# Attention in a one-core trunk layer: probabilities turned by VectorE's 32x32 blocks and transfers, not by TensorE

**Profiler page.** One profiled execution on the slowest core, in us unless ns is written; L12 is line 12 of the kernel. 1 busy time (PEld: TensorE's weight loads), 2 busy tenths in 40 slices (PEclk: granted clock), 3 DMA queues, 4 the chain that ended last, 5 costly groups with the idle time before them and its releaser, 6 DMA issues.

```text
span 1789.3 us, 26607 instructions
## 1 busy us (share of the span) xinstructions
PE 1779.4 (99%) x9956; PEld 1499.2 (84%) x9956; DVE 969.1 (54%) x1407; ACT 633.9 (35%) x1002; POOL 89.3 (5%) x92
## 2 busy tenths in 40 slices
PE   9999999999999999999999999999999999999998
PEld 7888888888888888788988888888888888888887
DVE  6444443369999989623544455565334544444333
ACT  5222322244545444422333344443222332223221
POOL 2111100000000000000000000000000011111000
PEclk9999999999999999999999999999999999999999
DMA  5323323323344443233222322322332322233332
GB/s 173 105 94 100 100 94 105 105 94 97 95 106 100 102 104 92 84 106 103 86 71 71 104 72 93 94 93 71 97 103 94 95 94 94 94 101 99 106 105 71
DMA packets 84402, 172.98 MB, mean 97 GB/s; under 512 B 36800, under 2 KB 44224, under 8 KB 84336
## 3 DMA queue, kind: packets, MB, share of 16 engines
q1 hardware_dynamic: 76288, 162.83, 29.1%
q10 hardware_dynamic: 8048, 9.24, 2.4%
HBM read 166.21 MB, written 2.16 MB: 94 GB/s over the span
## 4 chain that ended last, share of the span: by engine, by line
PE 99%; DVE 0%; DMA 0%; issue 0%; SPq 0%; ACT 0%; DVEq 0%
PE G L583 50%; PE I L583 16%; PE G L650 13%; PE G L603 8%; PE I L1085 1%; PE I L1061 1%; PE G L908 1%; PE I L1051 1%; PE I L845 1%; PE I L710 1%; PE I L854 1%; PE I L831 1%; PE I L1021 0%; PE I L1025 0%; PE I L815 0%; PE I L836 0%
## 5 line engine op out<-in xcount | busy, mean ns | idle before, releaser
L1720 DVE TENSOR_TENSOR WL<-RAW,WH 128x1024 fp32r<-128x1024 f32 x296 | 372.2, 1261 | 287.9 <-ACT WH L1182 278.5
L1182 ACT CAST WH<-RAW 128x1024 fp32r<-128x1024 f32 x295 | 306.4, 1047 | 226.1 <-PE I L583 125.8
L583 PE MATMUL G<-UH,WH 128*128 128x512 f32 x664 | 164.3, 389 | 0.0
L583 PE MATMUL G<-UL,WH 128*128 128x512 f32 x664 | 164.0, 389 | 0.0
L583 PE MATMUL G<-UH,WL 128*128 128x512 f32 x664 | 164.0, 389 | 0.0
L583 PEld LDWEIGHTS G<-UL,WH 128*128 128x128 f32 x664 | 124.6, 188 | 25.9
L583 PEld LDWEIGHTS G<-UH,WL 128*128 128x128 f32 x664 | 124.6, 188 | 25.9
L583 PEld LDWEIGHTS G<-UH,WH 128*128 128x128 f32 x664 | 124.5, 188 | 25.8
L583 PE MATMUL G<-NH,WH 128*128 128x512 f32 x448 | 113.5, 395 | 0.0
L583 PE MATMUL G<-NL,WH 128*128 128x512 f32 x448 | 110.7, 389 | 0.0
L583 PE MATMUL G<-NH,WL 128*128 128x512 f32 x448 | 110.7, 389 | 0.0
(11 more groups left out here) (355 smaller groups left out, 2618.0 us busy)
## 6 DMA issues: line engine op xcount, KB each, us to landing
RAW<-in_slabs SPq DMA_DIRECT2D x296, 512.0 KB, 3.5
cum_rows<-kept_rows ACTq DMA_DIRECT2D x16, 256.0 KB, 7.0
SU<-y_turned SPq DMA_DIRECT2D x112, 32.0 KB, 2.7
bias<-in_rel ACTq DMA_DIRECT2D x16, 128.0 KB, 3.3
bias<-in_rel ACTq DMA_DIRECT2D x16, 112.0 KB, 2.8
h<-in_x SPq DMA_DIRECT2D x6, 256.0 KB, 5.9
out_y<-h SPq DMA_DIRECT2D x4, 256.0 KB, 2.5
h<-in_x ACTq DMA_DIRECT2D x2, 256.0 KB, 3.6
```

The costliest lines, as they stand in the source:

```text
L583: ins = mm(dst, slab(W, n)[:, (k - k0) * P:(k - k0 + 1) * P], R[:, k, :], start=begin and which == 0 and k == k0, stop=end and which == 2 ...
L1182: nc.scalar.copy(slab(WH, n), RAW[:, n.slot, :]).then_inc(split_hi, 1)
L1720: V.tensor_tensor(slab(WL, n), RAW[:, n.slot, :], slab(WH, n).bitcast(F32), ALU.subtract).then_inc(split_lo, 1)
```

**Timings so far.**

| what | value |
| --- | --- |
| time, median of 3 runs | 1791.07 us (1790.86 to 1791.34) |
| time of the profiled execution | 1791.04 us |
| its span | 1789.3 us |
| TensorE busy | 1779.4 us, 99% of the span |
| VectorE busy | 969.1 us, 54% |
| ScalarE busy | 633.9 us, 35% |
| granted TensorE clock, mean | 1.0 |
| 128x128 turns by TensorE (L1061) | 160, from 1056.7 to 1223.3 us |

**Computes.**

```python
def one_chunk(inp):
    c, qb = inp
    start = c * CHUNK
    kb = lax.dynamic_slice_in_dim(kp, start, band, axis=1)
    vb = lax.dynamic_slice_in_dim(vp, start, band, axis=1)
    valid = (start - pad + jnp.arange(band)) >= 0
    s = jnp.einsum('bthd,bshd->bhts', qb, kb).astype(F32) * scale + bias
    s = jnp.where(valid, s, -jnp.inf)
    p = jax.nn.softmax(s, axis=-1).astype(vb.dtype)
    return jnp.einsum('bhts,bshd->bthd', p, vb)
```

**Modification.** VectorE transposes each 32x32 block of a head's scaled probabilities into a new tile PB. Sixteen transfers for each head, each of 32 partitions by 320 floats, then carry the blocks across partitions back into PR, which holds them turned: eight issued by SyncE among the slab loads, eight by ScalarE's queue. The copies out of PSUM are gone. The product with V reads PR in strides, in six matmuls for each head where there were four, and stands behind all 18 pieces of its half. The slab splits on VectorE are reordered, the bias loads stand behind the transfers, and the score tiles have new places. The waits of TensorE for a slab are split in one for WH and a later one for WL.

```diff
@@ SyncE
+            def move_probs(q, f):
+                for e in range(2):
+                    sp.wait_ge(sems["att_blocks"], after("att_blocks", q, 2 * f + e))
+                    for b in (0, 1):
+                        for s in range(4):
+                            into, source = probs_piece(e, b, s)
+                            sp.dma_start(into, source).then_inc(probs_moved[e], 16)
+
+            loads(ahead + 6 * (NG - 2) + 1, N_ATT + 10)
+            for q in range(NQ):
+                n = N_ATT + 6 * (q + 1)
+                next_load(At(n + 4))
+                move_probs(q, 0)
+                for s in (5, 6, 7):
+                    next_load(At(n + s))
+                next_load(At(n + 8))
+                move_probs(q, 1)
+                next_load(At(n + 9))
+            loads(N_ATT + 6 * NQ + 10, N_SLABS)
@@ common
+        def probs_piece(e, b, q):
+            return (PR[32 * q:32 * q + 32, e, 320 * b:320 * b + 320], PB[32 * b:32 * b + 32, e, 320 * q:320 * q + 320])
@@ TensorE
-            def att_turn(q, f, e):
-                pe.wait_ge(sems["att_scaled"], 16 * (q + 1) + 8 * f + 4 * e + 4)
-                ins = turn_blocks(e, (0, 1, 3))
...
             def att_pv(q, f):
...
-                pe.wait_ge(sems["att_pt_a"], after("att_pt_a", q, 2 * f + 1))
-                pe.wait_ge(sems["att_pt_b"], after("att_pt_b", q, 3 * f + 2))
-                for b in range(TT):
+                for e in range(2):
+                    pe.wait_ge(probs_moved[e], 256 * (2 * q + f + 1))
+                for b, slots, to in ((0, slice(0, 5, 4), 256), (0, slice(3, 9, 5), 0), (1, slice(1, 6, 4), 256),
+                                     (1, slice(9, 10), 128), (2, slice(2, 7, 4), 256), (3, slice(7, 8), 384)):
                     for e in range(2):
-                        src = PT2[:, e, :] if b == 2 else PT[:, e, PT_OFF[b]:PT_OFF[b] + (TT - b) * P]
+                        src = PR[:, e, :].rearrange("p (b s c) -> p s b c", b=4, c=32)[:, slots]
+                        width = P * src.shape[1]
                         hd = 2 * f + e
-                        ins = mm(I01[half(e), b * P:T], AV[b // 2][:, b % 2, hd * CH:(hd + 1) * CH], src,
-                                 start=b == 0, stop=b == TT - 1)
+                        ins = mm(I01[half(e), to:to + width], AV[b // 2][:, b % 2, hd * CH:(hd + 1) * CH], src,
+                                 start=(b, to) == (0, 256), stop=b == 3, skip_group_check=True)
...
                     att_s(q, f)
-                    att_pieces(q + 1, k, k + 11)
-                    att_turn(q, f, 0)
-                    att_turn(q, f, 1)
-                    att_pieces(q + 1, k + 11, k + 14)
+                    att_pieces(q + 1, k, k + 18)
                     att_pv(q, f)
-                    att_pieces(q + 1, k + 14, k + 18)
@@ ScalarE
+            def move_probs(q, f):
+                for e in range(2):
+                    act.wait_ge(sems["att_blocks"], after("att_blocks", q, 2 * f + e))
+                    for b in (2, 3):
+                        for s in range(4):
+                            into, source = probs_piece(e, b, s)
+                            act.dma_start(into, source).then_inc(probs_moved[e], 16)
...
                     for e in range(2):
                         att_exp(q, f, e)
+                    att_ahead(q, 3 * f)
+                    move_probs(q, f)
                     for e in range(2):
                         if 4 * q + 2 * f + e + 2 < 16:
                             load_bias(4 * q + 2 * f + e + 2)
-                    att_ahead(q, 3 * f)
-                    for e in range(2):
-                        att_pt(q, f, e)
@@ VectorE
+            def turn_probs(q, f, e):
+                dve.wait_ge(sems["att_scaled"], 16 * (q + 1) + 8 * f + 4 * e + 4)
+                if q or f:
+                    dve.wait_ge(probs_moved[e], 256 * (2 * q + f))
+                inc(V.transpose(PB[:, e, :].rearrange("p (q s c) -> p s q c", q=4, c=32),
+                                PR[:, e, :].rearrange("p (s q c) -> p s q c", q=4, c=32)), "att_blocks")
...
                     att_score(q, f, 0)
+                    if f and q + 1 < NQ:
+                        att_qk_lo(q + 1, 2)
+                    elif f:
+                        merge2_head(2)
+                    att_score(q, f, 1)
                     if f == 0:
                         lo(n + 1)
-                    else:
-                        att_ahead(q, 2)
-                    att_score(q, f, 1)
+                    elif q + 1 < NQ:
+                        lo(n + 5)
+                    for e in range(2):
+                        att_scale(q, f, e)
+                        turn_probs(q, f, e)
                     if f == 0:
                         lo(n + 2)
-                    att_scale(q, f, 0)
-                    att_scale(q, f, 1)
                     att_ahead(q, 3 * f)
-                    att_pt(q, f, 0)
-                    att_pt(q, f, 1)
```

More of the change, by code:

```diff
@@ L121 @@
         "gla_exp": 1, "gla_kt_copied": 1, "gla_r_tanh": 2, "gla_squares": 4, "gla_hi": 2,
-        "att_qk_hi": 4, "att_p": 4, "att_pt_a": 4, "att_hi": 2,
+        "att_qk_hi": 4, "att_p": 4, "att_hi": 2,
     },
@@ L128 @@
         "gla_o_ready": 4, "gla_lo": 2,
-        "att_scored": 16, "att_neg": 4, "att_recip": 4, "att_scaled": 16, "att_pt_b": 6, "att_lo": 2,
+        "att_scored": 16, "att_neg": 4, "att_recip": 4, "att_scaled": 16, "att_blocks": 4, "att_lo": 2,
     },
@@ L135 @@
         "gla_a_done": 1, "gla_kt_turned": 1, "gla_u_done": 2, "gla_o_done": 1, "gla_turned": 1,
-        "att_s": 2, "att_s_mid": 2, "att_turned": 4, "att_pv": 2,
+        "att_s": 2, "att_s_mid": 2, "att_pv": 2,
     },
@@ L197, in build @@
         late = ExitStack()
-        PT2 = sb("PT2", [P, 2, 256], F32, late)
+        AV1 = sb("AV1", [P, 2, 256], F32, late)
         mx = sb("mx", [P, 2, TT], F32, late)
@@ L219, in build @@
         bias = sb("bias", [P, 2, T])
-        AV = [sb("AV0", [P, 2, 256]), None]
+        AV = [sb("AV0", [P, 2, 256]), AV1]
         r = ExitStack()
@@ L301, in build @@
         AQL = sb("AQL", [P, 2, T], F32R, w)
-        AV[1] = sb("AV1", [P, 2, 256], F32, w)
         AKH = sb("AKH", [P, 2, T], F32R, w)
@@ L305, in build @@
         PR = sb("PR", [P, 2, 1280], F32, w)
-        PT = sb("PT", [P, 2, 2 * T], F32, w)
+        PB = sb("PB", [P, 2, 1280], F32, w)
         w.close()
@@ L343, in build @@
         y_blocks, y_moved = sem("y_blocks"), sem("y_moved")
+        probs_moved = [sem(f"probs_moved{e}") for e in range(2)]
         consts, half_bias, lr_ready = sem("consts"), sem("half_bias"), sem("lr_ready")
@@ L460, in _ @@
                 move_y(i + 1, (2, 3))
-            loads(ahead + 6 * (NG - 2) + 1, N_SLABS)
+            def move_probs(q, f):
[16 more added lines that the diff above has]
+            loads(N_ATT + 6 * NQ + 10, N_SLABS)
             for m in range(0, KT, 2):
@@ L572, in _, with need_hi @@
                 pe.sem_inc(sems[name], k)
+            def need_hi(n):
+                pe.wait_ge(split_hi, n.value + 1)
             def need_slab(n):
@@ L597, in fm_piece @@
                     pe.wait_ge(split_hi, n.value + 1)
-                if piece == (4 if fresh else 0):
+                if not fresh and piece == 0:
+                    need_hi(n)
+                if piece == 4:
                     need_slab(n)
@@ L642, in tm_tile @@
                 if j == 0 and thirds[0] == 0:
-                    need_slab(n)
+                    need_hi(n)
                 dst = G[:, (wn + j // 2).slot, (j % 2) * 256:(j % 2 + 1) * 256]
@@ L648, in tm_tile @@
                         if j == 0 and which == 0 and k == 4:
+                            need_hi(n + 1)
+                        if j == 0 and which == 2 and k == 0:
+                            need_slab(n)
+                        if j == 0 and which == 2 and k == 4:
                             need_slab(n + 1)
@@ L1044, in att_s @@
                         pe.wait_ge(sems["gla_lo"], last("gla_lo", HG - 1))
-                pe.wait_ge(sems["att_lo"], after("att_lo", q, f - 1))
                 for e, i, which in SCORE_ORDER:
+                    if (e, i, which) == (0, 2, 0):
+                        pe.wait_ge(sems["att_lo"], after("att_lo", q, f - 1))
                     if (e, i, which) == (0, 1, 0):
@@ L2359, in att_score @@
                 dve.wait_ge(bias_masked, e + 1)
-                dve.wait_ge(sems["att_turned"], after("att_turned", q, 2 * f + e - 2))
+                dve.wait_ge(sems["att_pv"], after("att_pv", q, f - 1))
                 for i in (3, 2, 0, 1):
@@ L2468 @@
 GK_EVICTED = 2 * HG
-P_OFF = {3: 0, 2: 512, 0: 896, 1: 1024}
+P_OFF = {2: 0, 0: 384, 3: 512, 1: 1024}
 def score_order():
     starts = []
-    for e, tiles in enumerate(((3, 2, 1, 0), (1, 3, 2, 0))):
+    for e, tiles in enumerate(((3, 1, 2, 0), (1, 3, 2, 0))):
         at = 0
@@ L2482 @@
 SCORE_ORDER = score_order()
-PT_OFF = {0: 0, 1: 512, 3: 896, 2: 1024}
```

**Estimate beforehand.** The prediction took TensorE, busy for 99% of the span, to bound the kernel. Waits of 38 us against 18.8 us saved made it 20 us slower, 1811 us, range 1793 to 1845 us.

**Effect.** Change in run time: +1.6%.

| what | before | after |
| --- | --- | --- |
| time, median | 1790.97 us (1790.86 to 1791.34) | 1818.99 us (1818.39 to 1820.31) |
| ratio to before, 95% interval | | 1.0157 (1.0145 to 1.0170) |
| time of the profiled execution | 1791.04 us | 1818.39 us |
| its span | 1789.3 us | 1816.7 us |
| TensorE busy | 1779.4 us | 1777.0 us |

The kernel became 28.0 us slower. The 20 turns of each half round (the last line of the earlier trace rows) are gone. In their place the waits of TensorE show a new line: who waited, for what, us in total, times, longest.

A forecast was written before the change was run, and what follows sets the result against it.

The forecast's parts named there:

- TensorE bounds the kernel, so the turns are a gain: Attention stage: removing the 20 turns of each half round saves TensorE 2.35 us, in eight halves 18.8 us.
- Strided reads and more, shorter matmuls of the product do not cost: Product with V: it keeps its columns, in a few more matmuls; no cost was put on it.
- The transfers' issue, 16 on each queue at 0.61 us or more, ends behind TensorE's 16.4 us of other work: Each half: last transfer lands at about 21.2 us, so TensorE waits 4.8 us, eight times 38 us.
- The clock may fall: Projections behind the pauses: the granted clock, 1.0 throughout, may fall and they run longer; no size given.
- Slab loads come in time: SyncE's queue: the late slab loads should still come in time; no size given.
- The strongest way to the other side, a faster kernel by issues of 0.35 us: Transfers landed at 17 us, TensorE waits under 1 us a half, kernel takes 1777 us; chance of faster 0.14.

**Why the prediction was right on the side and short on the size.**

The main cause of the measured 28.0 us: TensorE, which bounds this kernel, waits 29.3 us in eight pauses for the transfers that carry the 32x32 blocks across partitions, and its granted clock falls in or just behind seven of them. With the transfers left out and all else of the change kept, the kernel took 1776.01 us, 14.7 us faster than before; with them it takes 1818.99 us. So the transfers cost 43.0 us. Of these 29.3 us are waits, 12.4 us are products with V run at the lower clock (31.4 us for eight where 19.0 us is their time at full clock), and 1.3 us are left. The traces show 0.7 of these, 0.2 in the scores behind the products and 0.5 in the projections ahead of the pauses; the two profiled executions lie only 42.3 us apart.

Point by point:

- *TensorE bounds the kernel, so the turns are a gain.* Right: 1776.01 us without the transfers. The size, 18.8 us, was too large: 14.7 us measured. The row of 20 turns says 2.35 us, but the next matmul starts 2.10 us behind the first, 16.8 us in eight halves. Durations of pipelined matmuls overlap; starts should be subtracted. The other 2 us were not in the forecast at all: without the transfers the scores, which now stand right behind the product and wait for its result to be read out, take 3.1 us more than before in eight halves, the projections 2.2 us less, and the rest of the kernel 0.9 us more.
- *Strided reads and more, shorter matmuls of the product do not cost.* Right: 24 matmuls took 2.38 us, as did the 16 before.
- *The transfers' issue, 16 on each queue at 0.61 us or more, ends behind TensorE's 16.4 us of other work.* Right in mechanism and near in the numbers: in the half looked at, the first issue came 8.0 us behind the start of scoring (I had 8.6), the issues took 10.7 us (I wrote 10 and summed with 10.3), the product started 1.4 us behind the last one (I had 2.3), at 20.1 us (21.2), and TensorE's other work lasted 16.5 us. The wait came out at 29.3 us in all where I had 38: the issue took longer than I had it, the other two terms less, in a difference of two numbers near 20. That the number of issues sets their time is shown by a run with half as many transfers of double size: begun 3 us later, eight took 5.1 us where sixteen took 10.3, and the kernel took 1808.64 us, though its waits fell only from 29.3 to 24.7 us, as the larger transfers landed later.
- *The clock may fall.* This is the step that failed: I named it as a possible second price, put it on the projections behind the pause and left it out of the sum. It fell in seven of eight halves, in four during the pause and in three 0.3 to 1.2 us into the product, and it was the product that paid, 12.4 us. That the pause and not the reads made the products slow is shown by three things: one product behind a pause of 3.46 us, in which and behind which the clock stayed at 1.00, took 2.38 us in the same kernel; with the transfers and so the pauses left out all eight did; and with the pauses filled by 14 matmuls without use and the next slab load held back, all eight did and the clock stood at 1.00. The Trainium skill, TensorE: Matmul & The Clock Gate, HAM oscillation, describes a kernel in which waits for DMA between short groups of matmuls let the clock drop each time. By that page the trace agrees in kind, 4.53 us against 2.38 us for the same product, though here the clock did not drop each time.
- *Slab loads come in time.* Right in that TensorE did not wait for weights in the attention, yet they did not stay out of the matter. A slab load that SyncE issues ahead of ScalarE's last transfer delays the latter: with the pauses filled, the product started 3.5 us behind the last issue in the two halves where this came about and 1.4 us when the load was held back, and the kernel went from 1817.45 to 1811.45 us. The Trainium skill, DMA: Bandwidth & Descriptors, Issuing engines are not separate DMA queues, says that transfers of all issuing engines run on the same 16 engines and interleave. By that section the measurement agrees: ScalarE's transfers met SyncE's load.
- *The strongest way to the other side, a faster kernel by issues of 0.35 us.* Did not come: the issue took 0.60 and 0.62 us, whether a transfer carried 40 or 80 KB (80 KB where one transfer took both heads).

The too large gain (by 4 us), the too large wait (by 9 us) and the missing clock (12 us, and about 1 us beside it) leave the measured loss 8 us above the 20 us forecast, inside the range of 1793 to 1845 us. That the figure came so near is in part luck: the wait that was too large made up for most of the clock that was missing.

Open: why the clock stayed up behind a pause of 3.46 us in one half and fell behind one of 3.47 us in another. No run here tells, and the length of the pause does not decide it alone (below). Open too: why in some halves the sixteen issues took 11.1 to 12.1 us instead of 10.5 to 10.7. Not tried: the changed order of work with the turns still on TensorE, and one head's transfers alone.

**What to carry to other kernels.**

Work moved off the bounding engine pays only if its new path is shorter than the work that the bounding engine has left to cover it; draw both from the same start and compare the ends. Count the transfers first: at about 0.6 us an issue, for 40 KB as for 80 KB, sixteen on a queue are 10 us, and ScalarE, which issued them here, started nothing else meanwhile. Then add the landing, which does grow with size (1.9 us from issue at 40 KB, 2.6 us at 80 KB, medians). When TensorE is made to pause, price the work behind the pause at both levels of its clock.

**What was not expected of the hardware.**

- Behind pauses of 3.3 to 3.6 us the next 24 matmuls took anything from 2.38 to 4.53 us, by whether and when the granted clock fell; in three of eight halves it stood at 1.00 through the pause and fell within the product. Shorter pauses did not rule it out. In the two kernels with both heads in one transfer, 15 pauses lasted 1.95 to 3.17 us, and the product behind five of them was slow (3.49 to 4.04 us); behind the other ten it took 2.38 us, the longest pause among them.
- Filling the pauses brought six of eight products back to 2.38 us and yet gained next to nothing (1817.45 us against 1818.99 us), since the transfers landed later in two halves and ScalarE's late work showed as 3.6 us of new waits.
- In the changed kernel and in the one with the pauses filled, 14 of 16 halves had the issue of a 512 KB slab load on SyncE's queue begin 0.3 us behind the start of ScalarE's last transfer, and that transfer landed 1.3 us after the end of its issue. In the two halves where the slab load began 0.3 us ahead, it landed 3.3 and 3.4 us after.
- ScalarE's ordinary work stood still behind its sixteen transfers and the four bias loads that follow them: in the trace after, `ACT AKH L1605 <- issue: 40.2, 3, 13.5`, 13.5 us at the longest.
